# Order of ScalarE's work at the start of the S5 scan stage: sines, K evictions, first own eviction, diagonals

**Profiler page.** One profiled execution on the slowest core, in us unless ns is written; L12 is line 12 of the kernel. 1 busy time (PEld: TensorE's weight loads), 2 busy tenths in 40 slices (PEclk: granted clock), 3 DMA queues, 4 the chain that ended last, 5 costly groups with the idle time before them and its releaser, 6 DMA issues.

```text
span 2115.8 us, 32511 instructions; the slowest of 8 cores (2104.5 to 2115.8 us)
## 1 busy us (share of the span) xinstructions
PE 1844.4 (87%) x12048; PEld 1011.2 (48%) x12048; DVE 847.3 (40%) x1558; ACT 461.0 (22%) x1086; POOL 274.0 (13%) x267
## 2 busy tenths in 40 slices
PE   1789333497999998979999999999999999999997
PEld 1456222243444444434554554555455455545653
DVE  6488588732535353522515113211411221131127
ACT  3454521131424342411310000000000000000114
POOL 3002000000313131211010120121021012101100
PEclk9999566699999999989999999999999999999999
DMA  9752004635657477457174983598099539728604
GB/s 216 162 164 89 12 2 80 91 93 116 103 111 104 105 109 151 95 163 93 20 107 54 139 121 39 87 120 113 1 127 117 76 52 147 101 20 119 61 14 166
DMA packets 307641, 204.24 MB, mean 97 GB/s; under 512 B 219296, under 2 KB 278560, under 8 KB 303776
## 3 DMA queue, kind: packets, MB, share of 16 engines
q0 software_dynamic: 258688, 104.87, 42.6%
q1 hardware_dynamic: 48800, 97.31, 14.9%
HBM read 279.19 MB, written 27.82 MB: 145 GB/s over the span
## 4 chain that ended last, share of the span: by engine, by line
PE 55%; ACT 0%; issue 0%; DVE 0%; DVEq 0%; ACTq 0%
PE ps L1375 32%; PE ps L1399 16%; PE ps L1352 6%; PE ps L244 0%; PE ps L1388 0%; DVE actT L1440 0%; ACT sil L1490 0%; ACT sqs L1497 0%; DVEq L1297 0%; ACT mixT L276 0%; ACT small L1504 0%; DVE small L1463 0%; DVE small L1466 0%; DVEq L1439 0%; ACTq L1489 0%
## 5 line engine op out<-in xcount | busy, mean ns | idle before, releaser
L1375 PE MATMUL ps<-mixT,wgu 128*128 128x384 bf16 x4224 | 689.0, 326 | 1.5 <-ACT mixT L276 1.3
L1375 PEld LDWEIGHTS ps<-mixT,wgu 128*128 128x128 bf16 x4224 | 413.1, 98 | 275.9 <-issue 1.8
L1399 PE MATMUL ps<-w,actT 128*128 128x512 bf16 x1584 | 342.8, 379 | 9.6 <-DVE actT L1440 9.6
L1440 DVE TENSOR_TENSOR actT<-sil,ps 128x384 bf16<-128x384 f32 x132 | 73.2, 555 | 598.1 <-ACT sil L1490 598.1
L1409 DVE TENSOR_TENSOR xn<-xn,ps 128x512 f32<-128x512 f32 x252 | 171.9, 687 | 260.7 <-PE ps L1399 177.3
L1490 ACT ACTIVATE sil<-ps 128x384 f32<-128x384 f32 x132 | 64.8, 491 | 908.2 <-PE ps L1375 908.2
L1399 PEld LDWEIGHTS ps<-w,actT 128*128 128x128 bf16 x1584 | 154.5, 98 | 197.3 <-issue 11.8
L1326 POOL DMA_DIRECT2D wgu<-w_f x88 | 101.0, 1153 | 596.7 <-PE ps L1375 533.2
L1026 PE MATMUL ps<-wkv,hTp 128*128 128x512 bf16 x512 | 117.4, 384 | 24.3 <-DMA hTp<-hT_d 12.2
L360 PE MATMUL ps<-ring,wblk 128*128 128x384 bf16 (+1 forms) x768 | 124.7, 323 | 15.6 <-DMA wblk<-w_in 13.6
L1039 PE MATMUL ps<-wqg,hTo 128*128 128x512 bf16 x576 | 136.5, 382 | 0.0
(11 more groups left out here) (210 smaller groups left out, 1565.3 us busy)
## 6 DMA issues: line engine op xcount, KB each, us to landing
wgu<-w_f POOLq DMA_DIRECT2D x88, 512.0 KB, 8.5
w<-w_f POOLq DMA_DIRECT2D x11, 2048.0 KB, 17.3
xa<-xs SPq DMA_DIRECT2D x17, 1024.0 KB, 8.2
hTp<-hT_d SPq DMA_DIRECT2D x32, 512.0 KB, 4.9
xn<-xs SPq DMA_DIRECT2D x9, 1024.0 KB, 9.0
y<-yo SPq DMA_DIRECT2D x18, 512.0 KB, 2.7
hT_d<-ring SPq DMA_DIRECT2D x17, 512.0 KB, 7.6
wqg<-w_in POOLq DMA_DIRECT2D x8, 1024.0 KB, 11.8
```

What stands on the lines that cost most here:

```text
L1375: ins = pe.matmul(ps[pb + x][:, 0:cn], wgu[fc % 3][:, k, x, :], h2T[:, k, c0:c0 + cn], start=(k == 0), stop=(k == 15))
L1399: ins = pe.matmul(ps[4 + cb][:], actT[k][:, ri * 128:(ri + 1) * 128], w2[:, k, cb * 512:(cb + 1) * 512], start=(k == 0), stop=(k == G - 1))
L1440: v.tensor_tensor(out=actT[fi][:, c0:c0 + cn], in0=sil[n % 2][:], in1=ps[(n % 2) * 2 + 1][:, 0:cn], op=ALU.mult).then_inc(s_act, 1)
```

**Starting point.**

- time, median of 3: 2123.81 us (2123.35 to 2128.29)
- the profiled execution: 2117.44 us, span 2115.8 us (core 1)
- spans of the 8 cores: 2104.5 to 2115.8 us
- busy, share of the span: PE 87%, DVE 40%, ACT 22%, POOL 13%
- stretch 250 to 295 us: DVE busy 39.86 us, ACT 11.08, PE 9.58; granted TensorE clock 0.50
- stretch 295 to 420 us: DVE busy 107.25 us, PE 52.10, ACT 23.89; clock 0.67
- stretch 420 to 520 us: PE busy 82.94 us, ACT 28.37, DVE 25.62; clock 0.95
- idle of PE ahead of the retention products on reloaded tiles (L1026, `hTp`): 24.3 us, of which 12.2 ended by the loads of `hTp`

**Computes.**

```python
def s5_mixer(u, x0_re, x0_im, lam_re, lam_im, log_step, b_re, b_im, c_re, c_im, d, w_glu, b_glu):
    ...
    lam_bar = jnp.exp(lam_dt)
    b_bar = ((lam_bar - 1.0) / lam)[..., None] * b
    ...
    bu = jnp.einsum('nlgh,gph->lngp', ug.astype(jnp.complex64), b_bar)
    bu = bu.at[0].add(lam_bar[None] * x0)
    a = jnp.broadcast_to(lam_bar, (l, 1, S5_GROUPS, S5_STATE))
    _, xs = lax.associative_scan(_lin_combine, (a, bu), axis=0)
    y = jnp.einsum('lngp,ghp->nlgh', xs, c).real.reshape(n, l, S5_WIDTH)
    y = y + d.astype(f32) * uf
    y = jax.nn.gelu(y)
    y = y * jax.nn.sigmoid(y @ w_glu.astype(f32) + b_glu.astype(f32))
    ...
```

```python
    x = x + jnp.concatenate([s5_out, ret_out], axis=-1) @ w_out
    gate, up = jnp.split(h2 @ w_ffn_in, 2, axis=-1)
    x = x + (jax.nn.silu(gate) * up) @ w_ffn_out
```

**Patch.** ScalarE's order after `evict(0, 0)` becomes: sines, K evictions, `evict(0, 1)`, diagonals. Every instruction, its operands and its waits stay as they are, and so does the order of all other engines.

```diff
                 evict(0, 0)
+                for i, (j0, j1) in enumerate(ES):
+                    a.wait_ge(s_frac, i + 1)
+                    f, g = E8s[:, j0:j1, :], E8c[:, j0:j1, :]
+                    a.activation(out=g, in_=f, func=AF.Abs).then_inc(s_abs, 1)
+                    a.activation(out=f, in_=f, func=AF.Sin, scale=2 * math.pi).then_inc(s_abs, 1)
+                    a.wait_ge(s_abs, 2 * i + 2)
+                    a.activation(out=g, in_=g, func=AF.Sin, scale=-2 * math.pi, bias=small[:, 13:14]).then_inc(s_E, 1)
                 for ct in range(8):
                     a.wait_ge(s_k, ct + 1)
                     a.wait_ge(s_kz, ct // 4 + 1)
...
                     ins.then_inc(s_kev, 1)
-                for i, (j0, j1) in enumerate(ES):
-                    a.wait_ge(s_frac, i + 1)
-                    f, g = E8s[:, j0:j1, :], E8c[:, j0:j1, :]
-                    a.activation(out=g, in_=f, func=AF.Abs).then_inc(s_abs, 1)
-                    a.activation(out=f, in_=f, func=AF.Sin, scale=2 * math.pi).then_inc(s_abs, 1)
-                    a.wait_ge(s_abs, 2 * i + 2)
-                    a.activation(out=g, in_=g, func=AF.Sin, scale=-2 * math.pi, bias=small[:, 13:14]).then_inc(s_E, 1)
+                evict(0, 1)
                 a.wait_ge(s_dlo, 2)
                 for ct in range(8):
                     a.activation(out=diag[:, ct, 0, :], in_=ident_f[:], func=AF.Copy, scale=dsm_t[:, ct:ct + 1]).then_inc(s_diag, 1)
                     a.activation(out=diag[:, ct, 1, :], in_=ident_f[:], func=AF.Copy, scale=dlo[:, ct:ct + 1]).then_inc(s_diag, 1)
-                evict(0, 1)
                 for cp in range(4):
                     if cp < 3:
                         evict(cp + 1, 0)
```

**Predicted.** The prediction took VectorE's chain of four passes to bound the kernel where the change acts. Pass 0 starting 12.4 us earlier less a 0.5 us wait gave 11.9 us, from 2123.8 to 2112.0 us, range 2107.5 to 2117.5.

**Outcome.** The kernel now needs 0.63% less time.

The changed kernel takes 2110.2 us where the kernel before takes 2123.93: ratio 0.9937, 95% interval 0.9922 to 0.9951, so by this ratio 13.4 us less (10.4 to 16.6). Some executions are longer, with the cores of a die at a lower granted clock; ratios, intervals and averages over executions leave them out. The profiled execution took 2108.3 us, its slowest core (core 6) has a span of 2106.8 us. Averaged over the eight cores and over the timed executions, the span is 2101.4 us (13 executions), where two sets of the kernel before have 2114.2 and 2114.7 (23 and 12): 12.7 to 13.2 us less.

What follows compares the result with a forecast made beforehand.

Steps and rivals of the forecast that it cites:

- What bounds: VectorE's four passes of turn, scan and turn bound the kernel here; TensorE waits 24.15 us for the last Xb.
- The sines' own length: ScalarE's sines, moved ahead of the K evictions, start at 229.0, last 7.7 us and end near 236.8.
- The new wait: VectorE wants wzr at 254.3, the own eviction ends near 254.8: a new wait of about 0.5 us.
- The diagonals: ScalarE's 16 diagonals, 4.8 us, end near 259.6; hold up only the next prompt eviction, wanted some 20 us later, and out(0).
- The way to the end: Loads and stages behind are tied to this stage's own semaphores, so they should shift whole with the last Xb.
- the strongest danger: What follows gives the gain back, by reloads (TensorE already waits 12.2 us) or a later clock: about 2121 us.
- The sum: Pass 0 starts 12.4 us earlier, less 0.5 us wait: 11.9 us off VectorE's chain, 2112.0 us.

Runs made afterwards that it cites:

- E8s: Not a run: a buffer in the timelines, read by VectorE's TENSOR_SCALAR (L727) and ScalarE's ACTIVATE (L537).
- E8c: Not a run: a buffer in the timelines, written by ScalarE's ACTIVATE (L537); VectorE's L727 rows wait on ACT E8c (L540).

**Why the prediction was right.**

The main cause of the 13.4 us is the start of VectorE's chain of four passes. VectorE had its fractions (the reduced angles) ready and stood for 14.0 us, for sines that waited on ScalarE behind 12.45 us of K evictions, whose result pass 0 does not read. Timeline of VectorE, core 1 of the kernel before:

```profile
245.03 0.17 DVE L727 TENSOR_SCALAR L<-E8s 128x8 f32<-128x8 f32 x1 [14.04 <-ACT E8c L540]
...
249.44 0.18 DVE L727 TENSOR_SCALAR L<-E8s 128x24 f32<-128x24 f32 x1 [3.58 <-ACT E8c L540]
```

Timeline of ScalarE, the same core:

```profile
241.47 0.63 ACT L537 ACTIVATE E8c<-E8s 128x512 f32<-128x512 f32 x1
242.12 1.28 ACT L538 ACT_TABLE_LOAD   x1
```

Moved ahead, the sines let pass 0 start 9.7 us after the fractions instead of 22.3, and from there the four passes run on one after another. The eight cores agree in this distance to within 0.5 us (21.9 to 22.4 before, 9.5 to 9.9 now).

- What bounds. The forecast took the chain of VectorE from pass 0 to the last `Xb` as what sets the end of the stage, since TensorE waits 24.15 us for that `Xb`. It is so: in the old order with each K eviction made twice, pass 0 started 12.9 us later, the passes kept their 162.53 us, and the kernel took 15.1 us more (10.6 to 19.5). In the new order with half of the K evictions put back in front of the sines, pass 0 started 15.8 us after the fractions and the kernel took 5.9 us less (3.6 to 8.1).
- The sines' own length. The forecast carried over 7.7 us from the old place. They took 7.73 (230.14 to 237.87), with the same instructions on the same data. The copies behind them did not bring another load of a function table: the one load of 1.28 us ahead of the first Sin is the only one up to the Gelu of the first `out`. The Trainium skill, "ScalarE: Activation LUTs", section "Table sets: the hidden batching unit", says that cheap functions such as copy, identity and abs are in every set. By that the reordering adds no load, and the trace agrees: in both kernels there is one load in this stretch, of 1.28 us.
- The new wait. `wzr` is the own half of the states' inputs, which VectorE reads after the prompt half of pass 0. The forecast put VectorE's wait for the first `wzr` at 0.5 us, by setting the K evictions and the own eviction (5.5 us from first to last) one behind the other after the sines and comparing with VectorE's need. It measured 0.56 us. This is the term that could have cost most: with the diagonals left in front of the own eviction the same wait was 5.33 us and the gain 6.6 us instead of 13.4.
- The diagonals. The forecast said that, put last, they would hold up nobody but an eviction whose result is wanted some 20 us later. The trace has them end at 260.41, that eviction end at 264.85 and the pass that reads it start at 281.07. Moved by themselves the diagonals changed nothing (ratio 1.0002, 0.9993 to 1.0011). So this second move has no worth of its own, and is still worth 4.8 us of the whole (163.15 us from pass 0 to the last `out`, where it is 167.93 without this move): it pays only once the sines are early.
- The way to the end. The forecast expected the stages behind to shift whole and named their giving the gain back as the strongest danger, by the waits for the reloads of `hTp`. They did not: TensorE's idle time ahead of the products on `hTp` is as it was, 22.4 us before and 22.6 changed in the mean of the cores. In the cost groups of the page of the kernel before:

```profile
L1026 PE MATMUL ps<-wkv,hTp 128*128 128x512 bf16 x512 | 117.4, 384 | 24.3 <-DMA hTp<-hT_d 12.2
```

  and of the changed kernel:

```profile
L1026 PE MATMUL ps<-wkv,hTp 128*128 128x512 bf16 x512 | 120.5, 392 | 24.0 <-DMA hTp<-hT_d 12.7
```

  Those loads are issued on the semaphores of the work ahead of them. A shift of 12.9 us the other way, from the K evictions made twice in the old order, also came out whole (15.1 us, 10.6 to 19.5).
- The sum. The forecast had 12.4 - 0.5 = 11.9 us and 2112.0 us. The traces give 12.5 - 0.6 = 11.9 us up to the last `out`, and the kernel measured 13.4 us (10.4 to 16.6) and 2110.2 us. The 1.5 us between them are within the interval, and the span averaged over cores and executions fell by 12.7 to 13.2 us. Another 0.6 us were seen: from the start of the last `out` to the gate the changed kernel took 12.52 us in the mean of the cores instead of 13.14. On the two profiled cores that is a clock that came back a little earlier (shown below); what made it come earlier was not isolated. It does not go with the gain, since the changed order with each K eviction made twice, which gains nothing, has 12.56 us there.

What remained a risk until the runs was whether the K evictions had left the path. They had not. TensorE makes the own inputs behind the K products, and these wait for the K evictions to free PSUM, so the own eviction comes behind all of them. With each K eviction made twice in the changed order, pass 0 started just as early (9.6 us after the fractions), but VectorE's wait for `wzr` was 13.56 us, and the ratio to the kernel before was 0.9991 (0.9961 to 1.0021). The path up to the first `wzr` now leads through sines, K evictions and own eviction on ScalarE; VectorE's own work alongside ends 0.56 us sooner. Whether the own inputs and their eviction could go ahead of the K products and K evictions, on TensorE as well as on ScalarE, no run here tested; by the trace it could take away no more than these 0.56 us. The Trainium skill, "Trainium Architecture — The Big Picture", section "What this means for kernel authors", describes the engines as independent processors that hold each other up only where a semaphore is put between them. The trace agrees: no instruction was removed, and ScalarE is busy for 460.1 us now and 461.0 before; what changed is when each semaphore comes.

**What to carry to other kernels.**

When the bounding engine's chain starts on a product of a less busy engine, look at what that engine does in its queue between having the inputs and making the product. Order its work by when each result is wanted, and count in what another engine needs first. Here first come the tables, for pass 0 at 239.2. Then comes the own eviction, wanted some 16 us later, with the K evictions ahead of it only because TensorE's order puts the K products ahead of the own inputs. Last comes what nobody wants for another 24 us (the diagonals end at 260.4, and the first `out` starts at 284.8). Before counting the gain, lay the moved work beside the time at which the bounding engine wants its next input: this second deadline (`wzr`) was missed by 0.56 us only, and the sines' move without that of the diagonals loses 4.8 us more there. A move that measures as nothing alone can be half of a pair; test it with its partner in place.

**What the runs showed of the hardware that was not expected.**

- Cores of one execution differ by up to 9 us in a part that has no tie to the others: from the first product on `hTp` to the end they took 1648.9 to 1657.7 us before and 1649.9 to 1657.8 changed, in both kernels in two groups, 1649 to 1652 and 1655 to 1658. The shorter group waits less for the loads of `hTp`: 7.1 to 7.6 us before and 5.3 to 9.4 changed, where the longer group waits 11.2 to 12.6 and 11.7 to 14.3. With that TensorE's idle time ahead of the products on `hTp` is some 4 us shorter, out of 6.5 to 7 between the groups. Why these cores get their loads sooner, and where the rest lies, was not settled. Which cores are in which group changes from profile to profile, and together with the 6 us of scatter ahead of the stage it forbids reading a gain of 10 us from two spans.
- After waiting 24 us for the last `Xb`, TensorE comes back at the lower of its two levels, 1.2 GHz, and gets 2.4 GHz a few microseconds on, not always at the same place. In the kernel before, on core 1, the granted clock was 0.50 from 413 to 416 us, 0.70 from 416 to 420 and 1.00 from 420 to 425; on core 6 of the changed kernel it was 0.50 from 402.3 to 405, 0.85 from 405 to 408 and 1.00 from 408 to 412. In both kernels the first pair of products on `diag` took 0.88 us, but the second group on `Kop`, 3.07 us after it, took 2.01 us on core 1 before and 1.34 on core 6 of the changed kernel, and the group on `Cop` behind it 0.69 and 0.56. Together that is 0.80 us, all of the difference between these two cores from the last `out` to the gate (13.20 and 12.40 us). Timeline of TensorE, first of the kernel before:

```profile
416.13 2.01 PE L423 MATMUL ps<-uT,Kop 128*128 128x432 bf16 x6
418.07 0.69 PE L429 MATMUL ps<-Xb,Cop 128*32 128x144 bf16 x24
```

  and of the changed kernel:

```profile
405.39 1.34 PE L423 MATMUL ps<-uT,Kop 128*128 128x432 bf16 x6
406.66 0.56 PE L429 MATMUL ps<-Xb,Cop 128*32 128x144 bf16 x24
```
